# Every fourth row of the second expert table summed by VectorE, and the next mixer spread over the whole half-step

## The chip, the cores and the metric

The kernel runs on one core of one Trainium2 chip. A core has TensorE (PE, matrix products into PSUM), VectorE (DVE), ScalarE (ACT), GpSimd (POOL) and SyncE (SP), which work side by side, each through its own instructions in order, and wait for one another by semaphores. The metric is the device time of one launch in microseconds.

## The reference

Two layers are run for 512 prompt tokens and 8 sample tokens, width 1024, all in fp32. A layer is a mixer (recurrences over chunks) and then PEER, a feed-forward block with product keys, and a small embedding block:

```python
x   = LayerNorm(ALPHA * x + mix)
x   = LayerNorm(ALPHA * x + PEER(x))
x   = x + (p[i] W_ple) * sigmoid(x W_ple_gate)

# PEER, for each token: 8 heads, each picks 16 of 16384 experts
v1, i1 = lax.top_k(s1, 16);  v2, i2 = lax.top_k(s2, 16)
best, ci = lax.top_k(all 256 sums v1 + v2, 16)
expert = i1[ci // 16] * 128 + i2[ci % 16];  gate = softmax(best)
act = gelu(einsum('thkd,td->thk', u_tab[expert], x))
out = einsum('thk,thkd->td', gate * act, v_tab[expert])
```

So each token reads 128 rows of the first table (`u_tab`) and 128 rows of the second (`v_tab`), 4 KB each. That is most of what the kernel moves.

## The kernel before, in words

**Rows and ticks.** The prompt is four tiles of 128 tokens, the sample a tile of 8. A "row" of the kernel is one slot j (0 to 127) of one group g: a group is one tile in one layer, and the row is 128 gathered table rows, one per token, 512 KB from each table. There are 8 groups of 128 rows and two short ones of 8 rows for the sample: `ROWS`, 1040 rows in all. Two groups (and in odd steps the sample's) make a half-step; there are four half-steps, called steps here, which begin at rows 0, 256, 520 and 776. Every engine's program after the first mixer is one loop over ticks t = 0 to 1063. In tick t:

- GpSimd issues two indirect gathers: row t + 5 of the first table into the ring `GU` of 5 places, and row t + 5 - 24 of the second into the ring `GV` of 5 places (`fetch_u`, `fetch_v`, both recorded at L990). The first waits until VectorE has read the place, the second until TensorE has (`v_used`).
- VectorE multiplies row t with the tile and sums it along the row (`dot`, L1700): the 128 scores of the slot. Then come parts of the searches (`search`: a head's top 16 in four parts, lines L1610 to L1660), the gate weights, and stages of the mixer.
- ScalarE turns the weights of row t - 20 into a diagonal matrix (`diagonal`, L1232, a ring `DIAG` of 8).
- TensorE adds row t - 24 to the group's sum in PSUM with four records of a matrix product of the diagonal with 512 columns (`accumulate`, L774). With a group's last row, VectorE adds the sum to the tile (`add_experts`, L1746).

**The other work.** Beside the rows of a step, the next step's mixer runs (projections L473 and L505, scores L525 with their operands from GpSimd L927, ScalarE and VectorE L1398 to L1415, outputs L664, L687, then the query projections and the key scores "s"), and the embedding of a finished tile. These are cut into stages; `_spread` gives each a tick in proportion to a weight, and every engine runs in its tick loop the stages that are due. In the program before, a step's mixer stands in ticks 30 to 196 of the step (with the embedding in front of it, from 25). The searches have a tick each in the table `SEARCH`: those of the next step's first group in ticks 188 to 250, every second tick; those of its second group in ticks 0 to 62 of that step, every second tick; in the first step, group 1 has one part per tick from 30 to 61.

**What sets the order.** All of it is written out: an engine never takes an instruction before the one in front of it. The rings of five let VectorE and TensorE stand at most five ticks apart from what GpSimd has issued. The weights of mixer and embedding come through SyncE in 1 MB pieces.

Of the kernel before, what the change touches and what calls it, by code (L numbers as in the profile page):

```python
# [183 lines left out]


# [72 lines left out]
def build(nc, x_in, wstream, ptab, small, lnp, lblog, st_in, consts, utab, vtab, y_out, st_p, st_s):  # L258
# [6 lines left out]
    with ctx:  # L265
# [35 lines left out]
        ROT = view(13520, HT)  # L301
        KM = view(13784, 2, CT, 128)
        KMS = view(15832, NS, 128)
        SCT = view(16856, 2, 2, 128)
        SR = view(17368, 2, 96)
# [126 lines left out]
        def _(pe):  # L432
# [325 lines left out]
            def accumulate(v):  # L758
                kind, g, j = ROWS[v]
                if j == 0:  # L760
                    before = len({r[:2] for r in ROWS[:v]})
                    if before:
                        pe.wait_ge(sems["y_read"], before)
# [1164 lines left out]
```

## Time and profile before

| | |
|---|---|
| median of 3 runs | 4360.23 us (4348.1 to 4364.99) |
| the profiled execution | 4357.25 us, span 4355.5 us |
| PE, DVE, POOL busy | 3616.1, 2553.8, 2536.8 us |
| mean granted TensorE clock | 0.931 of 2.4 GHz |
| DMA moved | 1270 MB, of it gathers 1091 MB |
| first dot, last dot start | 377.8, 4275.5 us |

The page gives busy times of the whole span, forty slices, the chain that ended last and the costliest groups. Since every tick gathers the same 1.05 MB, the stages are best read as ticks: the start of the dot of a row marks where its tick begins on VectorE. By these starts, step 0 is 378 to 1403 us, step 1 to 2419, step 2 to 3499 and step 3 to 4276; the windows below are cut there and at the ticks in which the stages change.

### The profile page before, as it was taken

To read this page: it belongs to the slowest core of one execution; us is meant where nothing else is said; L and a number is where in the kernel's file an instruction comes from. 1 tells how busy PE (TensorE), PEld (TensorE's weight loads), DVE (VectorE), ACT (ScalarE), POOL (GpSimd) and SP (SyncE) were. 2 spreads that over 40 slices of the span, in tenths; PEclk is the share of its full clock that TensorE was granted. 3 is DMA by queue.
4 is the path that set the end of the run, shared out by engine and by line. 5 is a ranking of instruction groups with operands and counts; after the bars stand their busy time and mean duration, and the time that the engine had idled before them with its cause. 6 is when DMAs were issued, how large, how long until landed. Compare 5 with 4: busy or idle time off the path is not lost.

```text
span 4355.5 us, 42055 instructions
## 1 busy us (share of the span) xinstructions
PE 3616.1 (83%) x13468; PEld 2026.8 (47%) x13468; DVE 2553.8 (59%) x6604; ACT 1005.8 (23%) x2140; POOL 2536.8 (58%) x2420
## 2 busy tenths in 40 slices
PE   7786788998887798799987689889988668787878
PEld 6565454554542374455542256456545225222334
DVE  2536875753567756663458755467345778545442
ACT  2321122330221222332121223223122122111111
POOL 0202446765567645664667734577555777777773
PEclk9678898999999998898999999889999999999999
DMA  4025777787899887787999968667789999999996
GB/s 171 21 79 205 270 262 251 264 295 274 307 363 375 327 317 269 253 273 263 336 380 369 362 229 294 227 240 279 281 289 350 356 358 348 397 377 381 348 382 239
DMA packets 331050, 1270.02 MB, mean 292 GB/s; under 512 B 38336, under 2 KB 39616, under 8 KB 313808
## 3 DMA queue, kind: packets, MB, share of 16 engines
q0 software_dynamic: 299520, 1090.65, 69.2%
q1 hardware_dynamic: 31312, 176.67, 10.9%
q8 instruction: 111, 1.82, 0.2%
q14 instruction: 107, 0.88, 0.1%
HBM read 1259.74 MB, written 7.44 MB: 291 GB/s over the span
## 4 chain that ended last, share of the span: by engine, by line
PE 50%; POOL 16%; DMA 12%; DVE 12%; issue 7%; DVEq 3%; ACT 1%; ACTq 0%; SPq 0%; POOLq 0%
PE Y L774 20%; PE A L473 11%; DMA GV<-in_vtab,IDX 10%; POOL GU L990 8%; POOL GV L990 7%; PE D L687 4%; PE A L748 3%; DVE GU L1700 2%; PE A L505 2%; PE SCP L525 2%; PE A L664 2%; DMA GU<-in_utab,IDX 1%; POOL R L927 1%; DVE R L1398 1%; DVE R L1415 1%
## 5 line engine op out<-in xcount | busy, mean ns | idle before, releaser
L774 PE MATMUL Y<-GV,DIAG 128*128 128x512 f32 x4096 | 2054.7, 635 | 436.3 <-DMA GV<-in_vtab,IDX 405.6
L990 POOL DMA_INDIRECT GU<-in_utab,IDX x1024 | 1173.9, 1146 | 836.9 <-DVE GU L1700 473.6
L1700 DVE SCALAR_TENSOR_TENSOR GU<-GU,X 128x1024 f32<-128x1024 f32 x1024 | 1237.1, 1226 | 618.5 <-DMA GU<-in_utab,IDX 615.7
L990 POOL DMA_INDIRECT GV<-in_vtab,IDX x1024 | 1128.2, 1102 | 609.2 <-PE Y L774 384.5
L774 PEld LDWEIGHTS Y<-GV,DIAG 128*128 128x128 f32 x4096 | 764.3, 199 | 1495.2 <-issue 1256.1
L473 PE MATMUL A<-XT,WR 128*128 128x264 f32 (+1 forms) x2496 | 581.1, 389 | 16.3 <-ACT R L1191 10.4
L473 PEld LDWEIGHTS A<-XT,WR 128*128 128x128 f32 x2496 | 482.2, 194 | 143.8 <-issue 64.0
L1232 ACT ACTIVATE DIAG<-C,WGT 128x128 f32<-128x128 f32 x1024 | 367.1, 391 | 608.5 <-PE Y L774 440.1
L927 POOL TENSOR_TENSOR R<-R 128x256 f32<-128x256 f32 (+3 forms) x256 | 114.0, 478 | 211.0 <-PE SCP L525 121.9
L525 PE MATMUL SCP<-R,C 128*32 128x64 f32 (+3 forms) x512 | 110.8, 374 | 117.9 <-DVE R L1415 117.7
L687 PE MATMUL D<-WR,R 96*128 96x256 f32 (+3 forms) x800 | 180.9, 386 | 0.2 <-POOL R L945 0.2
L1398 DVE TENSOR_TENSOR R<-R,C 128x256 f32<-128x256 f32 (+3 forms) x256 | 78.2, 365 | 147.4 <-POOL R L927 147.1
L687 PEld LDWEIGHTS D<-WR,R 96*128 96x128 f32 (+3 forms) x800 | 138.2, 174 | 46.8 <-issue 10.0
L748 PE MATMUL A<-WR,XT 128*128 128x256 f32 (+1 forms) x640 | 149.0, 387 | 0.7 <-ACT XT L1029 0.7
L525 PEld LDWEIGHTS SCP<-R,C 128*32 128x32 f32 x512 | 56.8, 132 | 189.7 <-DVE R L1415 96.5
L505 PE MATMUL A<-WR,XT 128*128 128x256 f32 (+1 forms) x640 | 144.0, 379 | 0.0
L748 PEld LDWEIGHTS A<-WR,XT 128*128 128x128 f32 (+1 forms) x640 | 111.2, 175 | 50.1 <-issue 22.4
L505 PEld LDWEIGHTS A<-WR,XT 128*128 128x128 f32 (+1 forms) x640 | 108.1, 170 | 42.4 <-issue 15.9
L1573 DVE SCALAR_TENSOR_TENSOR X<-X,D 128x256 f32<-128x256 f32 (+1 forms) x40 | 16.7, 418 | 177.5 <-PE D L687 177.5
L1249 ACT ACTIVATE GATE<-GATE 128x16 f32<-128x16 f32 x64 | 13.7, 215 | 457.7 <-DVE IDX L1660 457.5
L1606 DVE TENSOR_TENSOR SG<-SG,D 128x256 f32<-128x256 f32 (+1 forms) x40 | 16.8, 419 | 158.7 <-PE D L753 156.3
L460 PE MATMUL A<-C,X 128*128 128x128 f32 (+1 forms) x160 | 28.5, 320 | 82.6 <-DVE X L1308 69.4
(216 smaller groups left out, 3042.8 us busy)
## 6 DMA issues: line engine op xcount, KB each, us to landing
WR<-in_wstream SPq DMA_DIRECT2D x96, 1024.0 KB, 7.1
WR<-in_wstream SPq DMA_DIRECT2D x36, 1280.0 KB, 8.6
GU<-in_utab,IDX POOLq DMA_INDIRECT x1024, 6.3
GV<-in_vtab,IDX POOLq DMA_INDIRECT x1024, 6.3
R<-in_lnp SPq DMA_DIRECT2D x14, 512.0 KB, 7.9
SS<-in_st_in SPq DMA_DIRECT2D x12, 384.0 KB, 4.6
out_st_s<-SS SPq DMA_DIRECT2D x12, 384.0 KB, 5.1
WR<-in_wstream SPq DMA_DIRECT2D x16, 256.0 KB, 5.9
```

Source lines behind the costliest of these rows:

```text
L473: last = nc.tensor.matmul(b[:, 0:w], wv[:, k, c * 128:(c + 1) * 128], XT[:, k, 0:w], start=(k == 0), stop=(k == KT - 1))
L505: last = nc.tensor.matmul(b[0:WID[n], 0:256], XT[:, k, l * 128:l * 128 + WID[n]], wt[:, k, :], start=(k == 0), stop=(k == KT - 1))
L525: last = nc.tensor.matmul(SCSUM[:, :, 0:wd], C[:, at + 30 - 2 * i:at + 62 - 2 * i], P[:, step % 2, k, :, 0:wd], start=(step % 4 == 0 and k ...
L664: last = nc.tensor.matmul(b[r0:r0 + rows, cols], state, Z[r, q, cols], start=False, stop=(c == chunks[-1]))
L687: last = nc.tensor.matmul(b[0:WID[n], 0:256], OT[0:rows, hd, l * 128:l * 128 + WID[n]], wt[0:rows, hd, :], start=(hd == EARLY[0]), stop=(h ...
L748: last = nc.tensor.matmul(b[0:w, 0:256], XT[:, k, l * 128:l * 128 + w], wg[:, k, :], start=(k == 0), stop=(k == KT - 1))
L774: last = nc.tensor.matmul(Y[0:rows, c], scaled, GV[:, v % RV, c], start=(j == 0), stop=(j == end - 1))
L927: last = nc.gpsimd.tensor_tensor(P[:, step % 2, i, :, 0:wd], b[:, :, at:at + 1].to_broadcast([128, NC, wd]), b[:, :, 0:wd], ALU.subtract)
L990: pool.indirect_dma_start(ring[:, i % places, :], None, table, bass.IndirectOffsetOnAxis(ap=idx, axis=0)).then_inc(fetched[i % places], 16)
L1232: nc.scalar.activation(DIAG[:, v % NDIAG, :], ident, ACT.Copy, scale=WGT[:, g % 2, j:j + 1]) \
L1398: last = nc.vector.tensor_tensor(p, p, m[:, 4 * iq + i:4 * iq + i + 1, 0:wd].to_broadcast([128, NC, wd]), ALU.min)
L1700: nc.vector.scalar_tensor_tensor(out=u, in0=u, scalar=1.0, in1=X[:, tile_of(g), :], op0=ALU.mult, op1=ALU.mult, accum_out=SCORE[:, g % 2, ...
```

## The change

Three things are changed together.

1. **Rows for VectorE.** `by_vector` marks rows of the groups: in steps 0 to 2 the slots j = 6, 10, 14, ..., 126 (62 in each step, 186 in all), and in the last 24 rows of the program the odd slots but the last (11). Such a row gets no diagonal and no product; VectorE adds it into a new SBUF tile `YS` in the tick after that in which TensorE would have done it, ahead of the tick's dot. ScalarE starts `YS` with ALPHA times the tile (`begin_sum`); `add_experts` then adds `YS` and the PSUM sum. GpSimd's gather into a place that such a row held waits for `v_added` in place of `v_used`, and stands in the program one tick later, in front of that tick's other gathers.
2. **The mixer's ticks.** The stages of a step's mixer are laid over ticks 30 to 256 of the step in place of 30 to 196.
3. **The searches.** Those of both groups of the next step stand one after the other, 64 parts from two ticks after the first key scores (tick 233 of step 0) to tick 66 of the next step.

Buffers are cut to make room: `DIAG` 8 to 6, `IDX` and `GATE` 4 to 3, the candidates share a buffer. There are no new DMAs, and the sample's rows are as they were.

```diff
-NDIAG = 8
+NDIAG = 6
+TAIL = NROW - LAG
+def by_vector(v):
+    kind, _, j = ROWS[v]
+    if kind == "s" or not 4 <= j < SLOTS - 1:
+        return False
+    return j % 4 == 2 if v < STEP_AT[3] else v >= TAIL and j % 2 == 1
...
+SPREAD, SEARCHED = 256, 68
...
-    _spread(_own, STEP_AT[_s] + _lead, STEP_AT[_s] + (196 if MIXED[_s] is not None else 70))
+    _spread(_own, STEP_AT[_s] + _lead, STEP_AT[_s] + (SPREAD if MIXED[_s] is not None else 70))
...
-    _searches(2 * _s + 1, [_a + i * (1 if _s == 0 else 2) for i in range(PH * 4)])
+    if _s == 0:
+        _searches(1, [_a + i for i in range(PH * 4)])
     if _s + 1 < STEPS4:
...
+        _begin, _end = TICK["s", _s + 1, 0] + 2, STEP_AT[_s + 1] + SEARCHED
+        _ticks = [_begin + i * (_end - _begin) // (PH * 8) for i in range(PH * 8)]
...
+        _searches(2 * _s + 2, _ticks[:PH * 4])
+        _searches(2 * _s + 3, _ticks[PH * 4:])
...
             def accumulate(v):
                 kind, g, j = ROWS[v]
+                if VEC[v]:
+                    return
...
             def fetch_v(i):
-                if i >= RV:
-                    pool.wait_ge(sems["v_used"], i - RV + 1)
+                if i >= RV and VEC[i - RV]:
+                    pool.wait_ge(sems["v_added"], VEC_NO[i - RV])
+                elif i >= RV:
+                    pool.wait_ge(sems["v_used"], PE_NO[i - RV])
...
+                if 0 <= t - 1 + RV - LAG < NROW and late(t - 1 + RV - LAG):
+                    fetch_v(t - 1 + RV - LAG)
                 if 0 <= t + RU < NROW:
                     fetch_u(t + RU)
-                if 0 <= t + RV - LAG < NROW:
+                if 0 <= t + RV - LAG < NROW and not late(t + RV - LAG):
                     fetch_v(t + RV - LAG)
...
+            def begin_sum(t):
+                if t < LAG + 1 or t - LAG - 1 >= NROW:
+                    return
+                v = t - LAG - 1
+                kind, g, j = ROWS[v]
+                if kind == "b" and j == 0 and g in SHARED:
+                    if v:
+                        act.wait_ge(sems["y_read"], groups_before(v))
+                    nc.scalar.activation(YS[:, :], X[:, tile_of(g), :], ACT.Copy, scale=ALPHA) \
+                        .then_inc(sems["sum_begun"], 1)
...
+            def add_row(v):
+                _, g, j = ROWS[v]
+                dve.wait_ge(sems["sum_begun"], SHARED.index(g) + 1)
+                dve.wait_ge(v_fetched[v % RV], 16 * (v // RV + 1))
+                dve.drain()
+                nc.vector.scalar_tensor_tensor(out=YS[:, :], in0=GV[:, v % RV, :], scalar=WGT[:, g % 2, j:j + 1],
+                                               in1=YS[:, :], op0=ALU.mult, op1=ALU.add).then_inc(sems["v_added"], 1)
...
+                if kind == "b" and g in SHARED:
+                    dve.drain()
+                    nc.vector.tensor_tensor(x, YS[:, :], Y[:, :], ALU.add).then_inc(sems["y_read"], 1)
+                    return
...
             for t in range(NTICK):
+                if t > LAG and VEC[t - LAG - 1]:
+                    add_row(t - LAG - 1)
                 if t < NROW:
                     dot(t)
```

The first place is TensorE's program in step 0, as the mixer of the next two tiles and the sample begins its projections: `A<-XT,WR` is a projection of eight products, `Y<-GV,DIAG` a row of the second table (two products each). Before:

```order
L473 MATMUL A<-XT,WR 128x264 x8
L774 MATMUL Y<-GV,DIAG 128x512 x2
L473 MATMUL A<-XT,WR 128x264 x8
L774 MATMUL Y<-GV,DIAG 128x512 x4
L473 MATMUL A<-XT,WR 128x264 x8
L774 MATMUL Y<-GV,DIAG 128x512 x2
L473 MATMUL A<-XT,WR 128x264 x8
L496 MATMUL D<-R,SM 128x264 x2
```

And now (L499 is the projection, L800 the row):

```order
L499 MATMUL A<-XT,WR 128x264 x8
L800 MATMUL Y<-GV,DIAG 128x512 x2
L499 MATMUL A<-XT,WR 128x264 x8
L800 MATMUL Y<-GV,DIAG 128x512 x2
L499 MATMUL A<-XT,WR 128x264 x8
L800 MATMUL Y<-GV,DIAG 128x512 x4
L499 MATMUL A<-XT,WR 128x264 x8
L522 MATMUL D<-R,SM 128x264 x2
L499 MATMUL A<-XT,WR 128x264 x8
L800 MATMUL Y<-GV,DIAG 128x512 x4
```

Between two projections there is now at times one row more and at times none: the projections stand further apart in ticks, and one row in four is missing here.

The second place is VectorE's program around tick 236 of step 0, where the searches for the next group run (L1614 to L1633 before): `GU,SCORE<-GU,X` is the dot. Before:

```order
L1700 SCALAR_TENSOR_TENSOR GU,SCORE<-GU,X 128x1024 x2
L1614 MAX VV<-R 128x8 x2
L1617 MAX_INDEX II<-VV,R 128x8 x2
L1621 MATCH_REPLACE R<-VV,R 128x128 x2
L1700 SCALAR_TENSOR_TENSOR GU,SCORE<-GU,X 128x1024 x2
L1614 MAX VV<-R 128x8 x2
L1617 MAX_INDEX II<-VV,R 128x8 x2
L1700 SCALAR_TENSOR_TENSOR GU,SCORE<-GU,X 128x1024 x2
L1632 CAST IF<-II 128x32
L1633 TENSOR_TENSOR CAND<-VV 128x256
L1614 MAX BEST<-CAND 128x8
```

And now (L1748 is the dot, L1662 to L1708 are parts of a search, L1793 the added row):

```order
L1748 SCALAR_TENSOR_TENSOR GU,SCORE<-GU,X 128x1024
L1662 MAX VV<-R 128x8 x2
L1665 MAX_INDEX II<-VV,R 128x8 x2
L1669 MATCH_REPLACE R<-VV,R 128x128 x2
L1793 SCALAR_TENSOR_TENSOR YS<-GV,WGT,YS 128x1024
L1748 SCALAR_TENSOR_TENSOR GU,SCORE<-GU,X 128x1024 x2
L1662 MAX VV<-R 128x8 x2
L1665 MAX_INDEX II<-VV,R 128x8 x2
L1748 SCALAR_TENSOR_TENSOR GU,SCORE<-GU,X 128x1024
L1680 CAST IF<-II 128x32
L1681 TENSOR_TENSOR EQT<-VV 128x256
```

Where a part of a search stood behind every second dot, it now stands behind two of three, with an added row behind every fourth.

On GpSimd every fourth gather of the second table now waits for VectorE's add (`v_added`) in place of TensorE's product (`v_used`); the number of gathers is the same.

## Rows read from the trace of the kernel before

**Rows 1.** The page: busy times; share of the chain that ended last.
```profile
PE 3616.1 (83%) x13468; PEld 2026.8 (47%) x13468; DVE 2553.8 (59%) x6604; ACT 1005.8 (23%) x2140; POOL 2536.8 (58%) x2420
...
PE 50%; POOL 16%; DMA 12%; DVE 12%; issue 7%; DVEq 3%; ACT 1%; ACTq 0%; SPq 0%; POOLq 0%
```

**Rows 2.** Windows, the four steps: start:end, us, busy of engines, clock, DMA share, GB/s.
```profile
378.00:1403.00 1025.00, 867.85 (x3506) 503.26 (x3506) 667.77 (x1791) 237.36 (x526) 610.27 (x572) 0.92 0.82 294
1403.00:2419.00 1016.00, 861.31 (x3062) 480.99 (x3060) 634.38 (x1685) 247.20 (x520) 631.94 (x614) 0.95 0.86 312
2419.00:3499.00 1080.00, 922.18 (x3675) 521.41 (x3674) 640.00 (x1615) 258.37 (x554) 645.69 (x596) 0.94 0.81 290
3499.00:4276.00 777.00, 605.57 (x1453) 248.23 (x1452) 451.35 (x1035) 145.97 (x345) 577.87 (x527) 0.96 0.98 372
```

**Rows 3.** The page's costliest groups (busy, mean ns of one | idle before, releaser).
```profile
L774 PE MATMUL Y<-GV,DIAG 128*128 128x512 f32 x4096 | 2054.7, 635 | 436.3 <-DMA GV<-in_vtab,IDX 405.6
L990 POOL DMA_INDIRECT GU<-in_utab,IDX x1024 | 1173.9, 1146 | 836.9 <-DVE GU L1700 473.6
L1700 DVE SCALAR_TENSOR_TENSOR GU<-GU,X 128x1024 f32<-128x1024 f32 x1024 | 1237.1, 1226 | 618.5 <-DMA GU<-in_utab,IDX 615.7
L990 POOL DMA_INDIRECT GV<-in_vtab,IDX x1024 | 1128.2, 1102 | 609.2 <-PE Y L774 384.5
```

**Rows 4.** Windows of step 0, by stretch.
```profile
378.00:483.00 105.00, 62.39 (x246) 43.83 (x247) 91.57 (x299) 16.68 (x43) 45.14 (x43) 0.79 0.78 273
483.00:626.00 143.00, 140.44 (x516) 93.39 (x515) 111.17 (x359) 36.94 (x80) 58.53 (x57) 0.98 0.81 285
626.00:961.00 335.00, 297.56 (x1590) 173.58 (x1590) 222.49 (x538) 97.64 (x197) 226.32 (x226) 0.87 0.74 255
961.00:1223.00 262.00, 234.73 (x856) 140.79 (x856) 107.25 (x209) 49.60 (x114) 143.99 (x127) 0.96 0.84 305
1223.00:1403.00 180.00, 132.73 (x305) 51.68 (x304) 135.29 (x389) 36.50 (x92) 136.28 (x122) 0.98 0.98 371
```

**Rows 5.** Windows of step 1, by stretch.
```profile
1403.00:1676.00 273.00, 239.50 (x800) 148.60 (x799) 187.11 (x521) 75.93 (x149) 153.68 (x140) 0.98 0.90 323
1676.00:2018.00 342.00, 288.48 (x1237) 157.22 (x1236) 214.26 (x584) 95.26 (x189) 209.79 (x232) 0.88 0.73 248
2018.00:2219.00 201.00, 187.68 (x706) 119.78 (x705) 78.79 (x136) 37.12 (x83) 117.23 (x105) 0.98 0.92 341
2219.00:2419.00 200.00, 145.65 (x325) 55.38 (x323) 154.22 (x445) 38.89 (x99) 151.25 (x138) 0.99 0.99 376
```

**Rows 6.** Windows of step 2 and of step 3's first 66 ticks.
```profile
2419.00:2738.00 319.00, 278.37 (x953) 163.10 (x953) 197.54 (x532) 80.46 (x164) 156.70 (x146) 0.97 0.82 292
2738.00:3062.00 324.00, 286.66 (x1561) 169.68 (x1559) 206.01 (x498) 93.64 (x190) 212.00 (x214) 0.88 0.70 243
3062.00:3314.00 252.00, 225.18 (x859) 137.42 (x858) 101.21 (x199) 47.67 (x108) 135.25 (x117) 0.97 0.83 296
...
3499.00:3698.00 199.00, 157.42 (x416) 76.78 (x416) 164.29 (x464) 48.49 (x104) 148.65 (x132) 0.97 0.96 353
```

**Rows 7.** Timeline of the program's end.
```profile
4276.86 43.16 PE L774 MATMUL Y<-GV,DIAG 128*128 128x512 f32 x100 [0.60 <-DMA GV<-in_vtab,IDX]
...
4320.05 1.22 DVE L1746 SCALAR_TENSOR_TENSOR X<-X,Y 128x1024 f32<-128x1024 f32 x1 [42.72 <-PE Y L774]
...
4325.80 1.22 DVE L1306 TENSOR_TENSOR X<-X,R 128x1024 f32<-128x1024 f32 x1
4327.10 1.22 DVE L1308 TENSOR_TENSOR X<-X,R 128x1024 f32<-128x1024 f32 x1
```

**Rows 8.** Groups of 1223 to 1403 us, ticks 196 to 256 of step 0.
```profile
L774 PE MATMUL Y<-GV,DIAG 128*128 128x512 f32 x252 | 124.9, 623 | 47.3 <-DMA GV<-in_vtab,IDX 44.4 <-ACT DIAG L1232 2.8
L1700 DVE SCALAR_TENSOR_TENSOR GU<-GU,X 128x1024 f32<-128x1024 f32 x61 | 73.8, 1223 | 33.9 <-DMA GU<-in_utab,IDX 33.8
```

**Rows 9.** Timeline, gather issues and dots of that stretch.
```profile
1268.92 0.94 POOL L990 DMA_INDIRECT GU<-in_utab,IDX  x1 [0.30 <-issue]
...
1269.80 1.20 DVE L1700 SCALAR_TENSOR_TENSOR GU<-GU,X 128x1024 f32<-128x1024 f32 x1
1270.17 1.65 POOL L990 DMA_INDIRECT GV<-in_vtab,IDX  x1 [0.30 <-issue]
```

**Rows 10.** Timeline, rows at the lower clock.
```profile
703.35 6.15 PE L774 MATMUL Y<-GV,DIAG 128*128 128x512 f32 x8
```

More of the change, by code:

```diff
@@ L80, with groups_before @@
 NTICK = NROW + LAG
+TAIL = NROW - LAG
[4 more added lines that the diff above has]
+    return j % 4 == 2 if v < STEP_AT[3] else v >= TAIL and j % 2 == 1
+VEC = [by_vector(v) for v in range(NROW)]
+VEC_NO = [sum(VEC[:v + 1]) for v in range(NROW)]
+PE_NO = [v + 1 - VEC_NO[v] for v in range(NROW)]
+DIAGONALS = [v for v in range(NROW) if ROWS[v][0] == "b" and not VEC[v]]
+DIAG_NO = {v: k for k, v in enumerate(DIAGONALS)}
+SHARED = sorted({ROWS[v][1] for v in range(NROW) if VEC[v]})
+def groups_before(v):
+    return len({r[:2] for r in ROWS[:v]})
 def tile_of(g):
@@ L300, in build @@
         T2 = view(10992, 4, HT)
[L301 to L305, printed above, removed]
+        ROT = view(12100, HT)
+        KM = view(13520, 2, CT, 128)
+        KMS = view(15568, NS, 128)
+        SCT = view(16592, 2, 2, 128)
+        SR = view(17104, 2, 96)
         SCROWS = slice(64, 64 + 2 * CH)
-        SCCOPY = R[SCROWS, 15832:15832 + HP]
+        SCCOPY = R[SCROWS, 15568:15568 + HP]
         QT = view(0, 8, HT)
-        SC = [view(4224, 2 * PH * NKEY), view(13784, 2 * PH * NKEY)]
+        SC = [view(4224, 2 * PH * NKEY), view(13520, 2 * PH * NKEY)]
         LNP = view(6864, 2, D)
@@ L759, in accumulate @@
                 kind, g, j = ROWS[v]
[L760 to L763, printed above, removed]
+                if VEC[v]:
+                    return
+                if j == 0 and v:
+                    pe.wait_ge(sems["y_read"], groups_before(v))
                 if kind == "b":
-                    pe.wait_ge(sems["diag_ready"], v + 1 - sum(r[0] == "s" for r in ROWS[:v]))
-                    scaled, rows, end = DIAG[:, v % NDIAG, :], 128, SLOTS
+                    pe.wait_ge(sems["diag_ready"], DIAG_NO[v] + 1)
+                    scaled, rows, end = DIAG[:, DIAG_NO[v] % NDIAG, :], 128, SLOTS
                 else:
@@ L1001, in fetch_u, with late @@
                 fetch(GU, utab, u_fetched, RU, i)
+            def late(i):
+                return i >= RV and VEC[i - RV]
             def fetch_v(i):
-                if i >= RV:
-                    pool.wait_ge(sems["v_used"], i - RV + 1)
+                if i >= RV and VEC[i - RV]:
+                    pool.wait_ge(sems["v_added"], VEC_NO[i - RV])
+                elif i >= RV:
+                    pool.wait_ge(sems["v_used"], PE_NO[i - RV])
                 fetch(GV, vtab, v_fetched, RV, i)
@@ L1225, in diagonal @@
                 kind, g, j = ROWS[v]
-                if kind == "s":
+                if v not in DIAG_NO:
                     return
@@ L1665, in search @@
                 c = slice(h * TOPK, (h + 1) * TOPK)
-                last = top(SC[g % 2][:, h * 2 * NKEY:(h + 1) * 2 * NKEY], part, GATE[:, g % 4, c],
-                           (IDX[:, g % 4, c], g // 4 * NEXP))
+                last = top(SC[g % 2][:, h * 2 * NKEY:(h + 1) * 2 * NKEY], part, GATE[:, g % 3, c],
+                           (IDX[:, g % 3, c], g // 4 * NEXP))
                 if part == 1:
```

38 lines of the change are left out of this document (17 added, 21 removed).

## The prediction

> **What bounds the kernel now.** I read the page's busy times and chain first, then a window for each step, then windows within the steps, because the mean hides that the stretches differ. TensorE is busy 83% of the span and holds half of the chain [rows 1]. But each tick also gathers 2 x 128 x 4 KB = 1.05 MB, and in step 3, which carries no mixer, TensorE is far from full (606 of 777 us) while the DMA engines are busy 98% at 372 GB/s [rows 2]. So there are two regimes. Where no mixer runs, a tick costs about 3 us and the gathers set it: in step 0, ticks 196 to 256 take 180 us with the DMA share at 0.98 and 371 GB/s [rows 4], and both TensorE and VectorE wait for gathers (44.4 and 33.8 us) [rows 8]. Where the mixer runs, TensorE sets it and the DMA engines idle: ticks 31 to 60 take 143 us with TensorE busy 140, and ticks 60 to 134, the score stretch, 335 us with TensorE busy 298, at 255 GB/s [rows 4]. Steps 1 and 2 repeat this [rows 5, 6]. A step thus alternates between 165 ticks that TensorE holds at 4.5 us (143 + 335 + 262 = 740) and 91 others at 3.1; work spread evenly would fill the holes of both.
>
> What a step cannot go under, all spread: gathers and weights move 1025 x 294 = 301 MB, 1016 x 312 = 317 and 1080 x 290 = 313 MB in steps 0 to 2 [rows 2]; at 376 GB/s, the rate of the quiet stretch of step 1 [rows 5], 801, 843 and 833 us.
>
> **The change, part by part.** A row of the second table costs TensorE 1.73 us at the full clock: 100 records, 25 rows, in 43.16 us [rows 7]. 62 rows a step are 107 us off 868, 861 and 922 [rows 2]. No row shows the new add. VectorE's product of two SBUF tensors of the same size takes 1.22 us and the next begins 1.30 later, and a scaled sum that reads PSUM takes 1.22 as well [rows 7]. I take 1.30, with the drain in front of it; the lower bound is 1.22, the upper is set by its wait for the gather (a rival below). That makes 62 x 1.30 = 81 us a step on VectorE, busy 634 to 668 [rows 2]. The diagonals that ScalarE no longer makes are worth nothing: ScalarE is busy 23% [rows 1]. The cut of DIAG to six places costs nothing in steps 0 to 2, where six diagonals still span eight rows, and I give it nothing in step 3, where TensorE waited for gathers.
>
> A search part costs VectorE, from step 0's quiet stretch: busy 135.3 less 61 dots of 1.30 (1.22 and the read of the accumulator) leaves 56 for 28 parts, 2.0 each; idle that is no wait for a gather is 180 - 135.3 - 33.9 = 11, 0.4 each [rows 4, 8]. So 2.4 us a part.
>
> GpSimd: an issue takes 0.94 us and 0.30 goes by between two [rows 9], so 2.48 us a tick if nothing holds it. The mean is 1.146 and 1.102 [rows 3]; the excess of 0.205 + 0.165 = 0.37 us per tick sits on issues such as the one of 1.65 us that began under a dot [rows 9]. An added VectorE instruction may do the same: 0 to 0.37 us each, I take 0.35. The Trainium skill, in "SBUF — State Buffer" under "Who interferes with whom", says that a VectorE instruction with two SBUF inputs contends with a GpSimd instruction that reads SBUF, not with one that only writes it. The add has two SBUF inputs, as the dot has, and the stretched issues agree with contention; were issues only writes, the rule would make the term zero, some 22 us less a step, and the mean in [rows 3] speaks against that.
>
> Now the stretches. The ticks after the change are counted from its table; a stretch keeps its own work and takes over ticks that the quiet stretch had.
>
> Step 0. Ticks 0 to 31 stay: 105 us. The next 29 ticks (143 us) become 41, with 10 adds: VectorE 111 + 12 x 1.3 + 10 x 1.3 = 140, TensorE 140 + 12 x 1.73 - 10 x 1.73 = 144, DMA 143 x 285 = 41 MB + 12 x 1.05 = 53 MB, 142 us. Three at one level; I take 155. The score stretch (335 us, 74 ticks) becomes 100 ticks with 25 adds: TensorE 298 + 1.73 = 299, VectorE 222 + 26 x 1.3 + 25 x 1.3 = 289, DMA 85 + 27 MB = 300 us, and GpSimd 226 + 0.6 x 74 of gaps + 26 x 2.48 + 25 x 0.35 = 344. GpSimd becomes the bound there. Now this stretch takes 1.13, 1.19 and 1.13 times its largest busy time in the three steps (335 / 298, 342 / 288, 324 / 287) [rows 4 to 6], for the mixer's chain through five engines; I keep 1.12: 385 us. The rest (262 us, 62 ticks) becomes 84: DMA 80 + 23 MB = 103 MB, 274 us, against TensorE 235 + 22 x 1.73 - 21 x 1.73 = 236; I take 278. Nothing is left of the 180. Sum 105 + 155 + 385 + 278 = 923, 102 less.
>
> Step 1 [rows 5]. The first 68 ticks (273 us) become 83, with 21 adds and 14 more search parts: VectorE 187 + 20 + 27 + 34 = 268, DMA 88 + 16 = 104 MB, 276; I take 290. Scores, 77 to 103 ticks: GpSimd 210 + 46 + 64 + 9 = 329, times 1.14, 376. Mix and queries, 51 to 69: DMA 69 + 19 = 87 MB, 233, I take 238. Eight last ticks, 26. Sum 930, 86 less.
>
> Step 2 [rows 6]. 72 to 89 ticks, 22 adds, 16 parts: VectorE 198 + 22 + 29 + 38 = 287, DMA 111 MB, 295; I take 310. Scores, 67 to 91: GpSimd 212 + 40 + 60 + 8 = 320, times 1.14, 365. 57 to 76 ticks: 94.5 MB, 251; 256. Sum 931, 149 less.
>
> Step 3. Its first 66 ticks hold 48 parts for 32 and 6 adds: VectorE 164 + 38 + 8 = 210 of 199 us [rows 6]: it becomes the bound, 218, 19 more. At the end, 25 rows of TensorE alone in 43.2 us [rows 7] become 14 of 1.73 = 24, under 13.1 MB of gathers = 35: 8 less.
>
> One term more: a search may now begin two ticks after TensorE's key scores, eleven before, and VectorE can stand a few ticks ahead of TensorE. Up to 5 ticks of 3 us in each of three steps; I take 5 us each, 15.
>
> Sum: -102 - 86 - 149 + 19 - 8 + 15 = -311, against the profiled execution's 4357 us (span 4355.5), which lies 3 us under the median: 4046, forecast 4045 us.
>
> **The rivals.** *All levels fill* (12%): the coupling factor is lower when no engine is crowded, and the score stretches run at GpSimd's sum, 344 + 329 + 320 = 993 in place of 1126. For it: step 3's DMA share of 0.98 [rows 2]. Against: it held in no score stretch. Some 90 of the 133 us come: 3955.
>
> *VectorE becomes the bound* (20%). It is in order, and while it waits for the mixer's chain its adds wait too. Idle in the score stretch is 335 - 222 = 113 us [rows 4]; if it stays as it is, that stretch takes 289 + 113 = 402 us, 17 over my 385; the drains in the two crowded search stretches add about 8% of 280 us, 22, and the ends 10 a step. For it: the load on VectorE rises from 668 to 749 us in step 0. About 50 us a step: 4195.
>
> *The clock falls* (7%). TensorE's granted clock is 0.87 and 0.88 where it is fed in pieces, 0.98 in the quiet stretches with 73% busy [rows 4, 5]; at the lower level two rows took 6.15 us, not 3.46 [rows 10]. With 761 busy of 923 us it could drop more often. At a mean of 0.75, step 0 holds 761 x 0.92 / 0.75 = 933, steps 1 and 2 955 and 1021, with 3% for gaps 2997 against my 2784: 4260. The Trainium skill says in "TensorE: Matmul & The Clock Gate", "HAM oscillation", that gaps before each piece of work leave the engine at half rate; the 6.15 us agree with half.
>
> *It does little* (5%): GpSimd was the pace all along and TensorE's share only looks large; 4350. Against it: 143 us with TensorE busy 140 [rows 4].
>
> *Slower: the gather ring runs empty* (8%). The add stands ahead of its tick's dot and waits for its own gather. While it waits, no place of GU comes free, GpSimd is held, and fewer gathers are under way. TensorE waited 405.6 us for second-table gathers [rows 3], where waiting held only itself. If 186 adds each cost 2.0 us of standstill, 372 us, the gain of 311 is gone: 4418. It decides from 311 / 186 = 1.7 us an add; in the quiet stretch TensorE's wait was 44.4 / 61 = 0.7 a row [rows 8].
>
> **How the numbers follow.** Forecast 48%. Range 3950 to 4230: from the case in which all levels fill to past the VectorE case; left out are the clock, little and slower, 20%. This kernel's measurement tells 0.5%, 22 us. Faster: 48 + 12 + 20 + 7 = 87%; within 5%; slower 8%.
>
> **What would show it.** Right: the score stretches at about 3.8 us a tick, GpSimd with fewer than 0.3 us idle between issues, DMA share over 0.9 in the last third of each step, no stretch under 3 us a tick in steps 0 to 2, TensorE busy near 3280 us. Wrong: VectorE waiting long ahead of the add's line for its gather; the granted clock under 0.85 for steps 0 to 2; score stretches still at 4.4 us a tick.

## The result, and the profile after

The changed kernel takes 4237.95 us (median of 4, 4221.8 to 4249.1), the kernel before on the same chip 4362.61. The ratio is 0.9724, 95% interval 0.9701 to 0.9746: 2.8% faster, some 120 us. The forecast was 4045 us, and its range ended at 4230; the gain is less than half of the 311 us forecast.

The page of the profile after: busy times, the chain by engine, and the groups that answer to [rows 3], with the new add (L1793).

```profile
PE 3365.8 (79%) x12680; PEld 1939.0 (46%) x12680; DVE 2793.3 (66%) x6801; ACT 962.6 (23%) x1957; POOL 2580.3 (61%) x2420
...
PE 40%; DVE 21%; POOL 12%; DMA 11%; DVEq 7%; issue 7%; ACT 1%; ACTq 0%; SPq 0%; POOLq 0%
...
L800 PE MATMUL Y<-GV,DIAG 128*128 128x512 f32 x3308 | 1769.9, 673 | 492.9 <-DMA GV<-in_vtab,IDX 451.0
L1016 POOL DMA_INDIRECT GU<-in_utab,IDX x1024 | 1165.1, 1138 | 750.4 <-DVE GU L1748 398.1
L1748 DVE SCALAR_TENSOR_TENSOR GU<-GU,X 128x1024 f32<-128x1024 f32 x1024 | 1240.1, 1228 | 443.5 <-DMA GU<-in_utab,IDX 441.3
L1016 POOL DMA_INDIRECT GV<-in_vtab,IDX x1024 | 1165.2, 1138 | 556.9 <-issue 237.8
...
L1793 DVE SCALAR_TENSOR_TENSOR YS<-GV,WGT,YS 128x1024 f32<-128x1024 f32 x197 | 255.5, 1297 | 68.9 <-DMA GV<-in_vtab,IDX 51.6
```

TensorE's busy time fell by 250 us [rows 1], though 788 records of 0.43 us, 341 us, are gone: the records that are left take 673 ns in the mean, before 635 [rows 3], as the granted clock fell from 0.931 to 0.883. In the chain TensorE has 40% for 50%, VectorE 21% for 12%. An add takes 1.30 us, as assumed. GpSimd's gather issues together take 2330 us for 2302 [rows 3]: 0.14 us for each of 197 adds, not 0.35 (against `e2` below, the same spread without adds, 0.16).

The windows of steps 0, 1 and 2 (us; busy PE, PEld, DVE, ACT, POOL; clock, DMA share, GB/s), cut at the ticks of the prediction's stretches (two cuts, at 485 and 2072, lie one tick later), the last row of the third being the first 66 ticks of step 3:

```profile
376.00:485.00 109.00, 64.01 (x249) 44.73 (x250) 96.02 (x311) 18.86 (x45) 46.12 (x44) 0.78 0.77 267
485.00:646.00 161.00, 143.69 (x510) 92.51 (x511) 141.91 (x410) 37.51 (x81) 80.94 (x77) 0.96 0.86 314
646.00:1034.00 388.00, 322.76 (x1652) 187.38 (x1650) 275.54 (x594) 102.31 (x206) 293.33 (x283) 0.85 0.85 301
1034.00:1354.00 320.00, 263.84 (x876) 153.18 (x876) 186.43 (x395) 57.92 (x131) 204.48 (x172) 0.89 0.88 325
```

```profile
1354.00:1664.00 310.00, 252.88 (x801) 157.24 (x799) 270.45 (x743) 81.54 (x160) 188.74 (x168) 0.88 0.92 342
1664.00:2072.00 408.00, 307.62 (x1277) 158.76 (x1277) 275.55 (x642) 101.29 (x192) 287.36 (x287) 0.84 0.79 280
2072.00:2324.00 252.00, 207.08 (x715) 132.72 (x713) 154.01 (x337) 46.64 (x103) 166.10 (x143) 0.92 0.94 347
2324.00:2354.00 30.00, 17.86 (x30) 6.08 (x31) 22.98 (x68) 5.87 (x14) 19.36 (x17) 0.83 1.02 409
```

```profile
2354.00:2692.00 338.00, 281.92 (x946) 167.09 (x945) 268.75 (x691) 83.85 (x169) 198.47 (x174) 0.90 0.88 316
2692.00:3056.00 364.00, 306.24 (x1629) 178.90 (x1628) 263.43 (x575) 99.59 (x201) 274.83 (x267) 0.85 0.84 295
3056.00:3347.00 291.00, 244.13 (x837) 145.30 (x836) 171.78 (x364) 52.83 (x116) 174.28 (x157) 0.92 0.88 326
3347.00:3578.00 231.00, 167.94 (x433) 84.64 (x432) 204.96 (x613) 58.30 (x122) 139.38 (x133) 0.87 0.91 323
```

Beside the forecast, in us:

| stretch | step 0 | step 1 | step 2 |
|---|---|---|---|
| first ticks and projections: forecast, measured | 105 + 155, 109 + 161 | 290, 310 | 310, 338 |
| scores | 385, 388 | 376, 408 | 365, 364 |
| rest of the step | 278, 320 | 238 + 26, 252 + 30 | 256, 291 |
| whole step, before | 1025 | 1016 | 1080 |
| whole step: forecast, measured | 923, 978 | 930, 1000 | 931, 993 |

Step 3's first 66 ticks take 231 us (218 forecast). Of the 193 us between forecast and result, 58 are in the first ticks and projections, 34 in the scores and 42 + 18 + 35 = 95 in the rest of the step, the largest part. There, no engine is busy more than 264 of its 320 us in step 0, and the DMA engines carry 325 GB/s.

A piece of it, the output projection of one column block. Timeline of the changed kernel (start, us, engine, line, [idle before <- releaser]):

```profile
1129.06 1.91 PE L800 MATMUL Y<-GV,DIAG 128*128 128x512 f32 x2
...
1130.76 14.47 PE L713 MATMUL D<-WR,R 96*128 96x256 f32 x60
...
1133.35 0.94 POOL L1016 DMA_INDIRECT GV<-in_vtab,IDX  x1 [0.30 <-issue]
1136.53 0.42 DVE L1621 SCALAR_TENSOR_TENSOR X<-X,D 128x256 f32<-128x256 f32 x1 [9.37 <-PE D L713]
...
1140.85 0.42 DVE L1621 SCALAR_TENSOR_TENSOR X<-X,D 128x256 f32<-128x256 f32 x1 [3.90 <-PE D L713]
...
1145.16 7.13 PE L800 MATMUL Y<-GV,DIAG 128*128 128x512 f32 x16
...
1145.27 0.41 DVE L1621 SCALAR_TENSOR_TENSOR X<-X,D 8x256 f32<-8x256 f32 x1 [4.00 <-PE D L713]
1145.61 1.21 DVE L1748 SCALAR_TENSOR_TENSOR GU<-GU,X 128x1024 f32<-128x1024 f32 x1
...
1147.10 2.83 POOL L1016 DMA_INDIRECT GU<-in_utab,IDX  x1 [12.81 <-DVE GU L1748]
```

In the tick of this piece TensorE works 14.5 us on three tiles without a break. VectorE stands at L1621 for them: its last dot ended at 1127 us and the next begins at 1145.6, so no place of GU comes free, and GpSimd's next gather waits 12.8 us. Then four rows come at once in 7.1 us, and further on TensorE waits for gathers (42.7 us in this stretch). Before, the pieces were as coarse, and VectorE waited 51.9 us for them where it now waits 58.0, but they stood closer together (ticks 136 to 159 of step 0, now 174 to 205), and TensorE was busy 235 of the stretch's 262 us [rows 4].

### The profile page after: what moved, and what is told of

It is laid out like the page before. It is cut to its first block, busy times and chain, and to the rows that moved or that the text cites. A ratio compares the mean times of both kernels' runs of the same rounds, so it can differ in the third digit from the quotient of the medians.

```text
span 4237.7 us, 40695 instructions
## 1 busy us (share of the span) xinstructions
PE 3365.8 (79%) x12680; PEld 1939.0 (46%) x12680; DVE 2793.3 (66%) x6801; ACT 962.6 (23%) x1957; POOL 2580.3 (61%) x2420
## 4 chain that ended last, share of the span: by engine, by line
PE 40%; DVE 21%; POOL 12%; DMA 11%; DVEq 7%; issue 7%; ACT 1%; ACTq 0%; SPq 0%; POOLq 0%
PE Y L800 14%; PE A L499 9%; DMA GV<-in_vtab,IDX 8%; POOL GV L1016 6%; POOL GU L1016 5%; DVE GU L1748 5%; PE D L713 4%; DMA GU<-in_utab,IDX 3%; PE A L774 2%; PE SCP L551 2%; DVE YS L1793 2%; PE A L531 2%; DVEq L1660 2%; DVE II L1665 1%; PE A L690 1%
## 5 line engine op out<-in xcount | busy, mean ns | idle before, releaser
L800 PE MATMUL Y<-GV,DIAG 128*128 128x512 f32 x3308 | 1769.9, 673 | 492.9 <-DMA GV<-in_vtab,IDX 451.0
L1748 DVE SCALAR_TENSOR_TENSOR GU<-GU,X 128x1024 f32<-128x1024 f32 x1024 | 1240.1, 1228 | 443.5 <-DMA GU<-in_utab,IDX 441.3
L1016 POOL DMA_INDIRECT GV<-in_vtab,IDX x1024 | 1165.2, 1138 | 556.9 <-issue 237.8
L800 PEld LDWEIGHTS Y<-GV,DIAG 128*128 128x128 f32 x3308 | 659.7, 212 | 1378.8 <-issue 1109.6
L499 PE MATMUL A<-XT,WR 128*128 128x264 f32 (+1 forms) x2496 | 578.2, 388 | 19.2 <-ACT R L1225 10.4
L499 PEld LDWEIGHTS A<-XT,WR 128*128 128x128 f32 x2496 | 480.7, 193 | 145.9 <-issue 66.6
L1267 ACT ACTIVATE DIAG<-C,WGT 128x128 f32<-128x128 f32 x827 | 304.1, 392 | 667.7 <-PE Y L800 573.0
L1793 DVE SCALAR_TENSOR_TENSOR YS<-GV,WGT,YS 128x1024 f32<-128x1024 f32 x197 | 255.5, 1297 | 68.9 <-DMA GV<-in_vtab,IDX 51.6
L953 POOL TENSOR_TENSOR R<-R 128x256 f32<-128x256 f32 (+3 forms) x256 | 128.8, 535 | 204.3 <-PE SCP L551 116.9
L551 PEld LDWEIGHTS SCP<-R,C 128*32 128x32 f32 x512 | 58.9, 137 | 232.0 <-DVE R L1463 117.5
L1621 DVE SCALAR_TENSOR_TENSOR X<-X,D 128x256 f32<-128x256 f32 (+1 forms) x40 | 16.8, 419 | 190.2 <-PE D L713 190.2
L1150 ACT ACTIVATE R<-A 96x256 f32<-96x256 f32 (+3 forms) x72 | 22.3, 310 | 339.6 <-PE A L690 262.9
```

What stands on the lines that cost most here:

```text
L499: last = nc.tensor.matmul(b[:, 0:w], wv[:, k, c * 128:(c + 1) * 128], XT[:, k, 0:w], start=(k == 0), stop=(k == KT - 1))
L551: last = nc.tensor.matmul(SCSUM[:, :, 0:wd], C[:, at + 30 - 2 * i:at + 62 - 2 * i], P[:, step % 2, k, :, 0:wd], start=(step % 4 == 0 and k ...
L800: last = nc.tensor.matmul(Y[0:rows, c], scaled, GV[:, v % RV, c], start=(j == 0), stop=(j == end - 1))
L953: last = nc.gpsimd.tensor_tensor(P[:, step % 2, i, :, 0:wd], b[:, :, at:at + 1].to_broadcast([128, NC, wd]), b[:, :, 0:wd], ALU.subtract)
L1016: pool.indirect_dma_start(ring[:, i % places, :], None, table, bass.IndirectOffsetOnAxis(ap=idx, axis=0)).then_inc(fetched[i % places], 16)
L1267: nc.scalar.activation(DIAG[:, k % NDIAG, :], ident, ACT.Copy, scale=WGT[:, g % 2, j:j + 1]) \
```

## Experiments

All were timed against the kernel before; the ratio to it is given with its 95% interval, about 10 us to either side. Stretches are compared in the profiled executions, so a difference of a few us in one of them says little by itself.

### The adds alone, the spread alone

`e1`: the rows of the change stay, mixer and searches go back.

```diff
-SPREAD, SEARCHED = 256, 68
+SPREAD, SEARCHED = 196, 64
...
+    _searches(2 * _s + 1, [_a + i * (1 if _s == 0 else 2) for i in range(PH * 4)])
```

> VectorE adds its 197 rows as in the changed kernel, but mixer and searches stand in their old ticks. If TensorE's load is what the change is worth (42 of a step's 62 rows fall in ticks 31 to 196, 1.73 us each, 73 us a step), it gives up to 218 us, about 4150 us. If the two parts need each other, because beside the denser work VectorE and GpSimd stand just behind TensorE, some 100 us, 4260. The theory that the added rows themselves hold VectorE and GpSimd (0.7 us or more of standstill each) expects no gain, 4350.

4347 us, ratio 0.9977 (0.9959 to 0.9995): 10 us, where TensorE lost 341 us of load. The third case, no gain, is nearest.

`e2`: `by_vector` returns False for every row.

```diff
-    return j % 4 == 2 if v < STEP_AT[3] else v >= TAIL and j % 2 == 1
+    return False
```

> All rows stay with TensorE; mixer over 226 ticks and packed searches as in the changed kernel. TensorE alone is then 868, 861 and 922 us of work over the whole step. If spreading fills the holes, steps 0 to 2 fall to about 1.06 times that, 2810 of 3121 us, and step 3 grows 25 us: 4075. If the pieces' own grain keeps the gathers waiting, as the changed kernel's mix stretch suggests (3.9 us a tick where no engine is busy more than 3.1), less than half of that: 4250. If VectorE at the packed searches is what counts, its first 66 ticks of each step are 10 to 25 us longer than in the kernel before and the total is 4300.

4231 us, ratio 0.9694 (0.9664 to 0.9723). The spread alone gives all that the change gives (0.9724); the adds on top give nothing. The second case, coarse grain, with 4250 expected, is nearest.

### The coarse pieces

`e3`: the changed kernel with a tick for each tile of the output projection.

```diff
-    out += [(("mix", s, c), 4.3 * len(tiles) * 2) for c in range(4)]
+    out += [(("mix", s, c, l), 8.6) for c in range(4) for l in tiles]
...
-                    yield "mix", s, c
...
+                        yield "mix", s, c, l
```

> The changed kernel with the output projection (the mix stage) cut from 4 pieces of up to 14.5 us of TensorE into one piece for each tile, each with its own tick on TensorE and VectorE. Theory A (coarse pieces: in the tick of the whole piece VectorE waits for TensorE, so no dot frees a place and GpSimd issues nothing) expects the mix and query stretches of steps 0 to 2 to fall by 40 to 80 us together, 4170 to 4200. Theory C (the lower clock of TensorE makes its rows late) and theory B (VectorE at the packed searches) expect no change, 4238 within 0.3%.

4166 us, ratio 0.9556 (0.9531 to 0.9581): 72 us less than the changed kernel. The window of step 0's four blocks (ticks 174 to 216), in the changed kernel, in `e3`, and in `e2`, where the pieces are coarse and there are no adds:

```profile
1047.00:1209.00 162.00, 123.31 (x353) 62.87 (x354) 70.51 (x116) 13.17 (x35) 99.28 (x81) 0.86 0.78 279
```

```profile
1046.00:1177.00 131.00, 112.24 (x361) 60.49 (x359) 69.41 (x117) 13.02 (x36) 97.61 (x84) 0.96 0.93 343
```

```profile
1034.00:1193.00 159.00, 134.63 (x407) 68.90 (x406) 57.57 (x107) 19.56 (x47) 99.02 (x81) 0.96 0.79 286
```

162 us become 131, at 343 for 279 GB/s; the blocks of steps 1 and 2 take 89 for 103 and 118 for 143 us. That is 70 of the 72 us, with TensorE doing the same products. The granted clock rose with it, from 0.86 to 0.96, but it is 0.96 in `e2` too, and there the same ticks take 159 us. Theory A is shown, and the theories of clock and searches are ruled out for this stretch.

The waits in these two windows (us in all, times, longest), first of the changed kernel and then of `e3`, say how:

```profile
DVE X L1621 <- PE D L713: 58.0, 12, 9.4
POOL GU L1016 <- DVE GU L1748: 30.4, 3, 12.8
```

```profile
DVE X L1622 <- PE D L714: 58.9, 12, 12.2
POOL GU L1017 <- DVE GU L1749: 7.7, 3, 4.5
```

VectorE waits for TensorE's pieces as long as before, 59 us in all. What the cut takes away is that three of these waits follow one another without a dot: GpSimd's wait for a free place of GU falls from 30 to 8 us.

`e4`: as `e3`, and VectorE's part of each piece stands two ticks later.

```diff
+            TICK["mixed", *_key[1:]] = min(TICK[_key] + 2, TICK["ln1", MIXED[_s], 0])
...
-                        yield "mix", s, c, l
+                        yield "mixed", s, c, l
```

> e3, and VectorE reads each piece of the output projection two ticks after the tick in which TensorE makes it, so that it need not wait for it. Coarse-piece theory: what is left of the wait (VectorE for TensorE's projection, 58 us in step 0 before the cut) goes, and the mix stretches, now 3.1 us a tick, come to the gathers' 2.9: 10 to 25 us faster than e3, 4140 to 4155. If the cut by tile took all that was to be had, 4166 within 0.2%; if TensorE now waits for its two banks, slower, 4180.

4142 us, ratio 0.9508 (0.9487 to 0.953), 24 less than `e3`; the stretches take 119, 84 and 108 us for 131, 89 and 118. As expected: in step 0's window VectorE's wait for TensorE's pieces falls from 58.9 to 8.3 us. The rest of the step, which the prediction put at 278, 264 and 256 us, takes 276, 260 and 255 in `e4`.

### The adds where VectorE is crowded

`e5`: adds only in ticks 74 to 232 of a step (in step 0 also before 74), and at the end; 137 in all.

```diff
-    return j % 4 == 2 if v < STEP_AT[3] else v >= TAIL and j % 2 == 1
+    if v >= STEP_AT[3]:
+        return v >= TAIL and j % 2 == 1
+    tick = v + LAG + 1
+    at = tick - max(a for a in STEP_AT[:4] if a <= tick)
+    return j % 4 == 2 and (74 if tick >= STEP_AT[1] else 0) <= at < 232
```

> The changed kernel, but VectorE adds rows only in ticks 74 to 232 of a step (in step 0 also before), so none where the searches are packed; TensorE has these rows back, 20 to 25 a step. Theory B (VectorE is the bound there) expects 20 to 25 adds of 1.3 us less a step, 60 to 90 us in all with step 3: 4160 to 4180. If instead TensorE or the gathers hold that stretch, no gain or a loss of up to 40 us: 4238 to 4280. Theory C expects a small gain too, since TensorE gets more to do there, with the granted clock in the first 48 ticks of steps 1 and 2 up from 0.71 to 0.84 to over 0.9.

4241 us, ratio 0.9732 (0.9709 to 0.9754): no gain, a miss for theory B as I had put it, though it named the right engine. Ticks 0 to 48 of step 1 fall from 185 to 178 us and ticks 0 to 53 of step 2 from 208 to 202; but the projections behind them, where TensorE has its rows back, rise from 124 to 132 and from 130 to 139. Why VectorE is the bound in the first 48 ticks shows in the changed kernel's window, with the projections behind it in the second row, and in VectorE's waits in those 48 ticks:

```profile
1354.00:1540.00 186.00, 129.35 (x346) 69.98 (x344) 161.92 (x457) 44.28 (x87) 108.09 (x97) 0.82 0.87 316
1540.00:1664.00 124.00, 123.53 (x456) 87.25 (x456) 108.53 (x287) 37.26 (x74) 80.65 (x71) 0.99 0.99 382
```

```profile
DVE GU L1748 <- DMA GU<-in_utab,IDX: 4.2, 2, 3.9
DVE SG L1654 <- PE D L779: 2.9, 1, 2.9
```

It is busy 162 of 186 us, and all its waits for others are about 8 us; the other 16 us are gaps of under 0.5 us each between its own instructions. In the projections TensorE is busy 123.5 of 124 us.

### Load of TensorE, load of VectorE, clock

`e6`: `e3` without any add (edit as in `e2`).

> The output projection cut by tile as in e3, mixer and searches spread, and all rows with TensorE. It says what VectorE's adds are worth once the coarse pieces are gone; e3 (with adds) took 4166. Theory: in each stretch the load that the adds take from TensorE comes back as load of VectorE and GpSimd at the same height, so no difference: 4150 to 4185. If the coarse pieces had hidden a gain of the adds, this kernel is slower than e3 by 40 us or more, over 4205. If the adds do harm, by 20 us or more faster, under 4145.

4151 us, ratio 0.9532 (0.9512 to 0.9553). No gain had been hidden by the coarse pieces: with them gone the adds still bring nothing, as expected; `e3` is if anything 0.25% slower.

`e7`: `e3`, and TensorE gets the old load back, without the waits.

```diff
                 if VEC[v]:
+                    for half in range(2):
+                        nc.tensor.matmul(Y[:, half * 512:(half + 1) * 512], NONE[:, :], C[:, 0:512],
+                                         start=False, stop=False)
                     return
```

> e3, and for every row that VectorE adds TensorE does four records of a product with a zero matrix on constant data, which waits for nothing: TensorE has its old load of 1.73 us a row back, VectorE keeps the add. Clock theory (the adds give back what they save because TensorE's granted clock falls, 0.93 to 0.89): the clock is back at 0.93 and the time falls or stays, 4140 to 4166. Load theory (TensorE's load still counts in the projections and queries, where it is busy over 97%): 4190 to 4230, slower than e3 by some 30 to 60 us. If neither clock nor load of TensorE counts, 4166 within 0.3%.

4233 us, ratio 0.9725 (0.9699 to 0.975). This separates the two sides of the change. `e7` less `e3` is TensorE's load with VectorE unchanged: 67 us. `e7` less `e6` is VectorE's adds with TensorE's load unchanged: 82 us, 0.42 for each. Each is uncertain by some 15 us, and they cancel. The 82 us are for all that comes with an add: VectorE's instruction, the later gather behind it, and the diagonal that ScalarE does not make. The clock theory falls: the profiled clock went from 0.893 to 0.924, and the kernel became slower, so the clock does not eat up what the relief gives. By stretch (us, in the profiled executions):

| stretch | `e6` no adds | `e7` both loads | `e3` adds |
|---|---|---|---|
| step 0, 31 to 72 (projections beside searches) | 156 | 164 | 163 |
| step 1, ticks 0 to 48 (searches) | 177 | 187 | 185 |
| step 1, 48 to 83 (projections) | 132 | 136 | 125 |
| step 2, 53 to 89 (projections) | 142 | 144 | 132 |
| scores: 72 to 174, 83 to 189, 89 to 182 of steps 0, 1, 2 | 397, 413, 379 | 405, 428, 387 | 403, 418, 377 |
| queries, 224 or 227 to 256 | 116, 115, 110 | 118, 114, 108 | 111, 110, 105 |

The second column less the first is what the adds cost, the second less the third what TensorE's relief gives. The windows of `e6`, step 1's first 48 ticks and step 2's projections, and of `e7`, step 1's first 48 ticks:

```profile
1305.00:1482.00 177.00, 139.77 (x426) 75.47 (x424) 148.08 (x445) 50.44 (x105) 103.53 (x100) 0.95 0.92 338
2481.00:2623.00 142.00, 141.86 (x514) 92.26 (x515) 78.43 (x195) 38.70 (x80) 72.03 (x66) 1.00 0.89 325
```

```profile
1333.00:1520.00 187.00, 141.15 (x422) 76.41 (x420) 161.56 (x454) 46.43 (x92) 108.75 (x99) 0.91 0.88 318
```

In these projections TensorE is busy 141.9 of 142 us, and there a row taken away is time. At the packed searches the adds raise VectorE's busy time from 148 to 162 us and the stretch by 8 to 10, whether TensorE is loaded or not. In step 0, where searches share the projections' ticks, the relief gives 1 us and the adds cost 8. In the scores the adds cost some 30 us and the relief gives some 20, over three steps: a good part of both sums, and no gain.

`e10`: `e4` without adds.

> e4 (output projection by tile, read by VectorE two ticks later) without any of VectorE's adds. The adds cost VectorE's side 82 us (e7 less e6) and gave back 67 us of TensorE's load (e7 less e3), so 10 to 20 us faster than e4: 4120 to 4132. If reading late made room in which the adds pay, slower than e4, over 4145.

4147 us, ratio 0.952 (0.9501 to 0.9538), 15 to 27 over what I expected and the same as `e4` within the intervals; in this base the adds neither cost nor gain.

`e11`: `e10` with adds in the projections and queries alone, 57 of them (13, 21 and 23 in steps 0 to 2; I had counted 55).

```diff
-    return False
+    tick = v + LAG + 1
+    s = max(s for s in range(4) if STEP_AT[s] <= tick)
+    at = tick - STEP_AT[s]
+    few = [(224, 256), (48, 66, 224, 256), (53, 66, 227, 256), ()][s]
+    many = [(62, 72), (66, 83), (66, 89), ()][s]
+    return any(a <= at < b and j % 4 == 2 for a, b in zip(few[::2], few[1::2])) \
+        or any(a <= at < b and j % 2 == 1 for a, b in zip(many[::2], many[1::2]))
```

> e10 with adds only where TensorE was busy over 97% in e6: the projections and the queries, 55 adds in steps 0 to 2, every second row of ticks 66 to 88 and every fourth elsewhere. There a row taken away is worth up to 1.73 us: with 55 rows up to 95 us, less what GpSimd, VectorE and the gathers hold behind it. Theory (the adds pay where TensorE is the bound, and only there) expects 20 to 45 us faster than e10, about 4090. If the adds cost the same as they give everywhere, the time of e10 within 0.3%.

4090 us, ratio 0.9393 (0.9375 to 0.9411): 57 us less than `e10`, 1.0 us for each add, where 197 everywhere brought none. It is the fastest kernel of the study, 3.4% under the changed one. In the profiled executions the two are 51 us apart: 16.5 in step 2's projections (15 adds), 19 in the three query stretches (24), 4 in step 1's projections (13), and in step 0's, with 5 adds beside searches, 1.5 lost. That makes 38 us, 0.7 for each add; the other 13 us lie where `e11` has no adds, and no run says why. Step 2's projections (ticks 53 to 89), to be read against the second row of `e6` above:

```profile
2456.00:2581.00 125.00, 122.38 (x474) 84.56 (x475) 97.07 (x208) 35.47 (x69) 80.65 (x67) 1.00 0.96 368
```

125 us for 142, at 368 for 325 GB/s, with 15 adds. That adds pay where TensorE is the bound is shown. That they pay only there follows by difference: 197 everywhere (`e4`) give no more than none (`e10`), so the others cost what these give.

### What holds the scores

`e8` is `e3`, `e9` is `e6`, each with this edit on GpSimd, which leaves out three of four of its differences in the mixers of steps 1 to 3:

```diff
-                    for i in range(4):
+                    for i in range(1 if s else 4):
                         at = 4 * iq + i
                         last = nc.gpsimd.tensor_tensor(P[:, step % 2, i, :, 0:wd],
```

> e3, with three of four of GpSimd's differences for the scores left out in the mixers of steps 1 to 3 (so the scores of these are not the reference's): 144 instructions of some 0.5 us, 72 us less of GpSimd. If GpSimd is the pace of the score stretch with the adds, as the prediction has it, 50 to 72 us faster than e3: 4095 to 4115. If the score stretch is held by the waits of the mixer's chain of engines or by TensorE, under 25 us: over 4140.

> e6 (no adds, by tile), with three of four of GpSimd's differences left out in the mixers of steps 1 to 3, as in e8, so that the scores of these are not the reference's. With the adds these 72 us of GpSimd were worth 40 us (e8 against e3). If GpSimd is the pace of the score stretch only once the adds have taken TensorE's load, they are worth less here, under 20 us: over 4130. If the score stretch hangs on GpSimd's part of the chain in any case, again 35 to 45 us: about 4110.

`e8` takes 4126 us, ratio 0.9483 (0.9461 to 0.9506), 40 less than `e3`; `e9` 4112, ratio 0.943 (0.941 to 0.9451), 39 less than `e6`. `e8` comes out between what its two theories expected, `e9` as its second has it: about half of the 72 us left out, and the same with adds as without. So GpSimd's part counts in either kernel, and not because the adds made it the bound.

`e12`: `e10`, GpSimd's pieces of the mixer a tick sooner (`work.run(t)` for `work.run(t - 1)`).

> e10, and GpSimd runs its own pieces of the mixer in their tick and no longer one tick later. In e6's score stretch no engine is busy more than 3.5 of 3.9 us a tick. If what is left is waiting along the mixer's chain (VectorE for GpSimd's differences), 10 to 30 us faster than e10. If the gathers that now stand behind these pieces lose as much, no difference, and if GpSimd now waits for TensorE in front of its gathers, slower.

4141 us, ratio 0.9502 (0.9481 to 0.9523): within the intervals of `e10`. Inconclusive: either waiting for the differences is not a large part of what is left, or the gathers that now stand behind these pieces lose as much.

## Why the prediction was wrong, point by point

- **That the change is faster, and that it comes from filling the holes:** right. The DMA share of steps 0 to 2 rose from 0.82, 0.86 and 0.81 [rows 2] to 0.85, 0.88 and 0.86, and the spread alone gives the whole gain (`e2`).
- **"Mix and queries" at the gathers' pace (274 for 278, 233 for 238, 251 for 256 us):** this is the step of the prediction that failed, with 95 of the 193 us. It took the stretch as the largest of the engines' sums, with 1% to 2% on top, and so assumed that work spread over ticks is spread inside them. The output projection comes in pieces of 14.5 us, and VectorE waits in the same tick; 95 us were missing here, 72 of them come back when the pieces are cut (`e3`) and 24 more when VectorE reads late (`e4`), and then the stretches take what was forecast, to 4 us.
- **The case that all rows taken from TensorE count alike:** I put the adds into every stretch's sum and never asked what the spread would give without them. In my own sums for step 0 TensorE (144, 299 and 236 us) was level with VectorE and the gathers in the projections and well under GpSimd or the gathers in the rest, which says that taking load from it is worth little; I should have priced the two parts apart. Measured: 67 us of relief, 82 of cost (`e6`, `e7`, `e3`).
- **VectorE at the packed searches, 290 and 310 us:** mis-sized. Measured 310 and 338. My sums for VectorE (268, 287) against its busy time (270, 269) show that the term was sound in step 1; in step 2 I took 48 search parts where the table puts 43, which moved nothing, as the gathers' 295 was the largest sum; what failed was the 5% taken on top of the largest sum: it was 12% and 15% (310 over 276, 338 over 295), since searches and projections follow one another inside the stretch, each with another engine full (VectorE 162 of 186 us, then TensorE 123.5 of 124). The window was too long to take one bound for it.
- **The score stretch at GpSimd's 344 us times 1.12:** 388 and 364 us came out where 385 and 365 were forecast, but step 1's took 408 for 376, and the reason given was not the right one. GpSimd's sum came out: 293 us busy and 52 between issues are 345 in step 0, for 344.

```profile
POOL GV L1016 <- issue: 26.9, 90, 0.3
POOL GU L1016 <- issue: 25.3, 94, 0.3
```

  But it was not the adds that made this the pace: without them, `e2`'s stretch takes 385 us too, and fewer GpSimd instructions help as much without adds as with them (`e8`, `e9`). The factor of 1.12 came from the kernel before, and that it fitted twice in three is in part luck.
- **GpSimd held 0.35 us by each add:** 0.14 against [rows 3], 0.16 against `e2`. A small term, 40% of what I took. The Trainium skill's rule ("SBUF — State Buffer", "Who interferes with whom"), that a VectorE instruction with two SBUF inputs contends with a GpSimd instruction that reads SBUF, agrees in sign; it gives no size.
- **Six diagonals cost nothing, the late start of the searches 5 us a step:** not tested apart. In step 0 VectorE waited once, 2.4 us, for key scores. Step 1's ticks in my sum add up to 263 of 264, one tick of 3 us short.
- **The end, 8 us less:** nothing. From the start of the last dot to the end it takes 79.8 us, before 80.0. The rows do not come at the gathers' 1.4 us. TensorE's products there, in the changed kernel:

```profile
4159.27 3.67 PE L800 MATMUL Y<-GV,DIAG 128*128 128x512 f32 x8 [0.59 <-DMA GV<-in_vtab,IDX]
...
4170.63 5.53 PE L800 MATMUL Y<-GV,DIAG 128*128 128x512 f32 x8 [2.87 <-DMA GV<-in_vtab,IDX]
...
4181.45 7.22 PE L800 MATMUL Y<-GV,DIAG 128*128 128x512 f32 x12 [2.73 <-DMA GV<-in_vtab,IDX]
4192.01 5.46 PE L800 MATMUL Y<-GV,DIAG 128*128 128x512 f32 x8 [3.35 <-DMA GV<-in_vtab,IDX]
```

  It now waits for gathers up to 3.35 us at a time, likely because a place of the ring of five is refilled only after its reader (no run tests it), and two rows in 5.5 us, at a granted clock of 0.70, for 3.7 at 1.00 show the lower clock.
- **The rivals.** *VectorE becomes the bound* (4195) is nearest in mechanism, for a part of each step: the packed searches. In step 0's scores VectorE was idle 112 us, as this rival has it, but `e2` shows that this idle time is not fixed: without adds it is 137 in a stretch as long. *The clock falls* (4260) is nearest in time, by luck: its time stands on a mean clock of 0.75, and steps 0 to 2 had 0.88. The clock did fall, but not where TensorE is the bound (0.99 in the projections shown above); `e7` brought it back and lost. TensorE was busy 3366 us in the changed kernel, not near 3280. The 6.15 us of [rows 10] fit its two levels: records start there 0.85 us apart and, for the last, 0.43. *The ring runs empty*: VectorE waited 51.6 us in all ahead of its adds, 0.26 each, far from 1.7. *It does little* (4350) fits `e1`, the adds alone, and not the change.

Not settled: what holds the scores at 3.9 us a tick in every spread kernel. TensorE, VectorE and GpSimd have room there (323, 276 and 345 of step 0's 388 us); the mixer's chain through five engines is the likely reason, but only GpSimd's part of it was tried. Step 1's scores, 32 us over the forecast, stay open with it.

## What to carry to other kernels

Before moving load off the busiest engine, find the stretches in which it is busy to the last microsecond and move it only there, and only if the engine that takes the load has room there: 57 rows so placed gave 57 us, 197 placed evenly none. A sum of busy times tells a stretch's time only if the pieces inside it are short against the slack that the buffers give. Here an estimate of that slack is 9 us, five rows of 3 us less the 6.3 us from issue to landing of a gather; pieces of 14.5 us were over it and those of about 5 us after the cut under it. Cut long pieces, or let the reader come later, before spreading them. And price two parts of a change apart even when they come together.

## What the runs showed of the hardware that I had not expected

TensorE's clock and the kernel's time can move against each other: with 341 us of empty products added, the granted clock rose from 0.893 to 0.924 and the kernel took 67 us more. The page's busy times of `e6` and `e7` show how near TensorE's are while VectorE's differ by the adds:

```profile
PE 3540.1 (85%) x13468; PEld 2022.9 (49%) x13468; DVE 2545.0 (61%) x6604; ACT 1026.0 (25%) x2147; POOL 2546.4 (61%) x2420
```

```profile
PE 3577.4 (85%) x13468; PEld 2042.0 (48%) x13468; DVE 2795.3 (66%) x6802; ACT 963.1 (23%) x1957; POOL 2575.0 (61%) x2420
```
